# A final norm's gain as one row of 4 KB spread by TensorE, in place of five broadcast transfers

### What does this kernel compute?

```python
def _rmsnorm(x, g):
    xf = x.astype(jnp.float32)
    out = xf * lax.rsqrt(jnp.mean(xf * xf, axis=-1, keepdims=True) + EPS)
    return (out * g.astype(jnp.float32)).astype(x.dtype)
...
    for e in range(N_EXPERTS):
        a = x @ w1[e] + b1[e]
        glu = jnp.minimum(a[:, ::2], SWIGLU_LIMIT)
        lin = jnp.clip(a[:, 1::2], -SWIGLU_LIMIT, SWIGLU_LIMIT)
        act = glu * jax.nn.sigmoid(SWIGLU_ALPHA * glu) * (lin + 1)
        out = out + combine[:, e:e + 1] * (act @ w2[e] + b2[e])
...
    y_prompt = _rmsnorm(h_p, norm_final)
    y_sample = _rmsnorm(h_s, norm_final)
```

### Which lines change?

The row of norm_final goes in one transfer of 4 KB to partition 0 of the end place. GpSimd writes a row of ones. In the last pair, before step t = 6, TensorE multiplies ones by the row into PSUM banks 6, 7 and 5; ScalarE copies them to `gfin` and `gfin_q`, and VectorE waits for these copies instead of the transfers. Two semaphores of the end became one.

```diff
+        ones_f = route[0:1, 552:680]
...
+        gfin_row = fin3[0:1, 0, :]
...
             def load_end(c):

                 sp.wait_ge(w_used, (c * PAIRS + PAIRS - 1) * LOADS + 2)
-                sp.dma_start(gfin, norm_final.unsqueeze(0).to_broadcast([P, D])).then_inc(gfin_in, 16)
-                for g in range(4):
-                    sp.dma_start(gfin_q[32 * g:32 * g + 32], norm_final[g * D // 4:(g + 1) * D // 4].unsqueeze(0)
-                                 .to_broadcast([32, D // 4])).then_inc(gfin_in, 16)
+                sp.dma_start(gfin_row, norm_final.unsqueeze(0)).then_inc(gfin_in, 16)
...
+            pool.wait_ge(count_step, 1)
+            pool.memset(ones_f, 1.0).then_inc(pool_parts, 1)
...
+                if last:
+                    act.wait_ge(gfin_ps, c + 1)
+                    for half in range(2):
+                        act.activation(gfin[:, half * HALF:(half + 1) * HALF], ps[:, 6 + half, :], ACT.Copy)
+                    act.activation(gfin_q, ps[:, 5, 0:D // 4], ACT.Copy).then_inc(gfin_sb, 1)
                 act.wait_ge(ohgT_ps, n + 1)
...
-                dve.wait_ge(gfin_in, c * 80 + 80)
+                dve.wait_ge(gfin_sb, c + 1)
...
+            def spread_gfin(c):
+
+                pe.wait_ge(gfin_in, c * 16 + 16)
+                pe.wait_ge(pool_parts, 5)
+                for half in range(2):
+                    mm(ps[:, 6 + half, :], ones_f, gfin_row[:, half * HALF:(half + 1) * HALF], start=True, stop=True)
+                for g in range(4):
+                    last = mm(ps[32 * g:32 * g + 32, 5, 0:D // 4], ones_f[:, 0:32],
+                              gfin_row[:, g * D // 4:(g + 1) * D // 4], start=True, stop=True)
+                last.then_inc(gfin_ps, 1)
...
                 for t, banks in order:
+                    if last and t == 6 and banks[0] == 0:
+                        pe.wait_ge(added, before + 2)
+                        spread_gfin(c)
                     if t % 2 == 0 and banks[0] == 0:
                         slot = [landed(pe, c, p, t + e) for e in range(2)]
```

More of the change, by code:

```diff
@@ L310, in build_step @@
             sem(n) for n in ("b_ps", "end_ps", "end_added", "fsq_sb", "fbias_sb", "frt_sb", "stored")]
-        fmul_sb, fleft_sb = [sem(n) for n in ("fmul_sb", "fleft_sb")]
+        fleft_step = sem("fleft_step")
+        gfin_ps, gfin_sb = sem("gfin_ps"), sem("gfin_sb")
         STEPS = [(c, l) for c in range(2) for l in range(LEVELS)]
@@ L971, in finish @@
                 if first:
-                    act.wait_ge(fmul_sb, 1)
+                    act.wait_ge(fleft_step, 1)
                     act.wait_ge(fbias_sb, 4)
                     act.activation(fin3[:, 1, 0:HALF], fin3[:, 1, 0:HALF], ACT.Copy,
-                                   scale=frstd[:, 1:2]).then_inc(fleft_sb, 1)
-                    act.wait_ge(fleft_sb, 1)
+                                   scale=frstd[:, 1:2]).then_inc(fleft_step, 1)
+                    act.wait_ge(fleft_step, 2)
                     act.dma_start(y_prompt[0, P:2 * P, 0:HALF], fin3[:, 1, 0:HALF]).then_inc(out_done, 16)
@@ L1441, in finish @@
                     dve.wait_ge(end_added, 2)
-                    dve.tensor_tensor(fin3[:, 1, 0:HALF], h3[:, 1, 0:HALF], gfin[:, 0:HALF], ALU.mult).then_inc(fmul_sb, 1)
+                    dve.tensor_tensor(fin3[:, 1, 0:HALF], h3[:, 1, 0:HALF], gfin[:, 0:HALF], ALU.mult).then_inc(fleft_step, 1)
                 for i in range(2):
```

### What did one profiled run look like?

One profiled execution on the slowest core, in us unless ns is written; L12 is line 12 of the kernel. 1 busy time (PEld: TensorE's weight loads), 2 busy tenths in 40 slices (PEclk: granted clock), 3 DMA queues, 4 the chain that ended last, 5 costly groups with the idle time before them and its releaser, 6 DMA issues.

```text
span 1107.4 us, 12108 instructions
## 1 busy us (share of the span) xinstructions
PE 1052.6 (95%) x5229; PEld 469.6 (42%) x5229; DVE 260.5 (24%) x523; ACT 172.9 (16%) x417; POOL 30.9 (3%) x67
## 2 busy tenths in 40 slices
PE   8999999999999999999999899898998899899986
PEld 6767856343433434343433334242434343433322
DVE  4745544112121202020202011121212020202013
ACT  3562023010101111010101102020201010101102
POOL 6000022000000000000000000000000000000000
PEclk9999999999999999999999899999999999999999
DMA  9942896999999999999999999999999999999994
GB/s 304 358 175 76 298 365 234 396 410 429 426 428 427 429 426 428 428 428 427 428 427 426 429 428 427 428 427 428 428 427 428 428 427 426 428 428 426 428 420 165
DMA packets 52265, 431.94 MB, mean 390 GB/s; under 512 B 5350, under 2 KB 16302, under 8 KB 26768
## 3 DMA queue, kind: packets, MB, share of 16 engines
q1 hardware_dynamic: 50144, 428.52, 93.1%
q0 software_dynamic: 608, 2.04, 0.6%
q10 hardware_dynamic: 1456, 0.57, 0.2%
HBM read 427.63 MB, written 3.48 MB: 389 GB/s over the span
## 4 chain that ended last, share of the span: by engine, by line
PE 64%; DMA 34%; issue 1%; DVE 1%; ACT 1%; ACTq 0%; SPq 0%; DVEq 0%
DMA ring<-in_expert_w 33%; PE ps L2034 29%; PE ps L2090 9%; PE ps L1617 5%; PE ps L1956 3%; PE ps L1930 3%; PE ps L1598 3%; PE ps L1761 2%; PE ps L1633 2%; PE ps L1703 1%; PE ps L1769 1%; PE ps L1940 1%; PE ps L1860 1%; PE ps L2009 1%; PE ps L2062 0%
## 5 line engine op out<-in xcount | busy, mean ns | idle before, releaser
L2034 PE MATMUL ps<-ring,mem 128*64 128x512 f32 x2040 | 461.2, 599 | 21.6 <-DMA ring<-in_expert_w 21.6
L2034 PEld LDWEIGHTS ps<-ring,mem 128*64 128x64 f32 x2040 | 146.3, 137 | 302.9 <-issue 300.5
L2090 PE MATMUL ps<-ring,mem 128*64 128x512 f32 x1024 | 223.9, 594 | 4.4 <-ACT mem L921 3.7
L1411 DVE TENSOR_TENSOR mem<-mem,ps 128x1024 f32<-128x1024 f32 x30 | 36.6, 1222 | 455.3 <-PE ps L1956 421.1
L2090 PEld LDWEIGHTS ps<-ring,mem 128*64 128x64 f32 x1024 | 72.5, 137 | 144.0 <-issue 136.4
L926 ACT ACTIVATE mem<-ps 128x264 f32<-128x264 f32 x16 | 6.3, 391 | 443.1 <-PE ps L2009 443.0
L1930 PEld LDWEIGHTS ps<-mem 128*128 128x128 f32 x600 | 65.4, 173 | 13.4 <-issue 12.2
L1930 PE MATMUL ps<-mem 128*128 128x128 f32 x600 | 70.1, 276 | 0.0
L1617 PE MATMUL ps<-ring 128*128 128x266 f32 x256 | 60.3, 391 | 0.0
L1956 PE MATMUL ps<-mem 128*128 128x512 f32 x120 | 60.0, 620 | 0.0
L1617 PEld LDWEIGHTS ps<-ring 128*128 128x128 f32 x256 | 47.6, 190 | 11.0 <-issue 3.1
(11 more groups left out here) (306 smaller groups left out, 576.5 us busy)
## 6 DMA issues: line engine op xcount, KB each, us to landing
ring<-in_expert_w SPq DMA_DIRECT2D x180, 2048.0 KB, 39.7
ring<-in_expert_w SPq DMA_DIRECT2D x17, 1024.0 KB, 28.1
ring<-in_w_in SPq DMA_DIRECT2D x6, 2048.0 KB, 21.7
ring<-in_expert_w SPq DMA_DIRECT2D x12, 512.0 KB, 10.2
ring<-in_w_in SPq DMA_DIRECT2D x2, 1024.0 KB, 8.7
ring<-in_state_rec SPq DMA_DIRECT2D x4, 512.0 KB, 10.5
ring<-in_w_out SPq DMA_DIRECT2D x1, 2048.0 KB, 14.6
ring<-in_w_out SPq DMA_DIRECT2D x2, 1024.0 KB, 6.3
```

The lines of the kernel that those rows point to most:

```text
L1411: dve.tensor_tensor(h3[:, m], h3[:, m], ps[:, 4 + 2 * m:6 + 2 * m, :].rearrange("p a n -> p (a n)"), ALU.add)\
L2034: done = mm(ps[CAP * e:CAP * e + CAP, b, :], xgT3[:, t, CAP * e:CAP * e + CAP], w_late[:, col - 2 * D:col - 2 * D + HALF] if first and (t, ...
L2090: done = mm(ps[CAP * e:CAP * e + CAP, 4 + half, :], actT3[:, 4 * v + t, CAP * e:CAP * e + CAP], ring[:, slot[e], col:col + HALF], start=(v ...
```

### How fast was the old version?

| what | value |
|---|---|
| time, median of 3 runs | 1109.6 us (1108.56 to 1109.88) |
| span of the profiled execution | 1107.4 us |
| PE (TensorE) busy | 1052.6 us, 95% |
| mean rate of the transfers | 390 GB/s |
| chain that ended last | PE 64%, DMA 34% |
| last product of the second weight matrices ends | 1094.20 us |
| VectorE's first add of the end (L1425) | 1095.37 us |
| last small product (L1977) | 1098.53 us, 0.24 us long |

### Faster or slower?

Run time went up by 1.9%.

The changed kernel takes 1129.11 us (median of 5 runs, 1128.4 to 1129.77) against 1109.06 us of the kernel before measured beside it (5 runs): a ratio of 1.0186, 95% interval 1.0176 to 1.0197. It is 20.05 us slower. The profiled execution has a span of 1127.3 us, against 1107.4 before.

The account below looks back on a forecast made before the run. The transfer queue was taken to set the pace until 1071.98 us, then a chain of products and vector steps. 16.2 + 2.6 - 1.1 + 2 = 19.7 us on 1109.6 gave 1129 us, range 1124 to 1135.

Parts of the forecast that it names:

- the change removes nothing from the path: End of last pair: norm_final lands at 1085.4, VectorE needs it about 1095; removing 0.64 MB of traffic gives the end nothing.
- the products would meet a row not yet there: Before step t = 6, last pair: row issued at 1072.39 earliest, landing about 1084.6; TensorE stands from 1068.4 until then.
- the small transfer would not slip past the backlog: SyncE's queue behind the weight loads: 32 KB transfers took 13.0 us there; the row should land at about 1084.6.
- The strongest way to the other side: Row lands some 2 us after issue, stall mostly hidden: near 1114 us, or 1109 if there before 1068; no separate chance.
- the row might come still later: End of last pair: row lies on a transfer engine still working at 1090, giving about 1134 us; no separate chance.
- a stall of 16.2 us: Before step t = 6 of the last pair: TensorE stands from 1068.4 until the row lands about 1084.6, adding 16.2 us.
- 2.6 for the products: Behind the stall: two products of 512 columns, 1.98 us, and four quarter ones, 0.64 us, together adding 2.6 us.
- an old wait of 1.1 for weights: Before 1071.98 in the last pair: the existing 1.1 us wait is absorbed, so it is subtracted.
- 2 for the slow clock behind it: After the stall: TensorE restarts at the lower of its two clock levels, estimated to add 2 us.

### Why was the prediction right?

**The main cause.** The kernel became slower because TensorE waits for norm_final before step 6 of the last pair, while SyncE issues that row behind all its weight loads. The row was issued at 1072.09 us, TensorE was there at 1068.29 and went on at 1083.25: 14.96 us of standing, on the chain that sets the end. With the row issued at 1050.93 from another queue and everything else kept, the kernel took 1111.94 us instead of 1129.11. With the late row kept and the products moved to where it has landed, it took 1112.08 us. Each alone gives back 17 of the 20 us.

**That the change removes nothing from the path** held by the traces, though no run takes the old broadcast away and changes nothing else. Its 0.64 MB stood behind the last weights, and VectorE first used them at 1095.4 us. The forecast had them landed at 1085.4, ten us earlier; that holds for the first of the five transfers alone. The last of the other four was issued at 1079.1 us and took 15.0, the longest of them, so all five were there only at 1094.1. The old broadcast was off the path by 1.3 us and not by ten. In the kernel before, the last wait for weights that moved the chain ended at 1071.98, before norm_final was issued at 1072.39. The two kernels without the stall (row issued early, spread moved late) are still slower than before, at 1.0027 and 1.0031.

**That the products would meet a row not yet there** was the core of the forecast, read from the order of the program. The change altered the size of the transfer, not its place in SyncE's stream, and the new reader stands 27 us earlier than the old one (1068.3 against 1095.4). It held.

**That the small transfer would not slip past the backlog.** The strongest way to the other side was a row that lands 2 us after its issue. In the queue of the weights the 4 KB took 11.2 us from issue to use. The old transfers of 32 KB had taken 12.8 to 15.0. With the row issued at the same moment on the idle queue, TensorE went on after 4.3 us. So this small transfer was fast in the queue that held nothing before it, and not in the other.

**That the row might come still later** (about 1134 us, if it lay on a transfer engine that works until 1090) did not happen. The row was there by 1083.25, when the engines had begun to run out of work (share busy 0.79 from 1082, 0.51 from 1084), while others worked on until about 1090. The forecast had no ground on which to say which engine would carry the row; that it was one of the early ones was luck.

**The sizes.** The forecast added a stall of 16.2 us, 2.6 for the products, less an old wait of 1.1 for weights that the stall would cover, and 2 for the slow clock behind it: 19.7 us. Measured is 20.05. The stall was 14.96, 1.2 less than forecast, because the row landed at 1083.25 or earlier and not at 1084.6. The products for the spread are 2.47 us at full clock, near the 2.6. The wait for weights of 1.1 us vanished as forecast. The term that was sized too low is the clock: 2 us forecast, 3.7 found. From the restart at 1083.25 to the end of the next 16 records of weight products at 1093.6 it took 10.4 us; with the stall filled by extra products, so that the clock stayed at 1.00, the same work took 6.7 us (1084.80 to 1091.5), and the kernel 1125.12 us, 4.0 less. Of these 3.7 us, 2.2 fall to the spread itself (4.68 us against 2.47), 0.3 to the turning of the gates and 1.2 to the weight products behind them: the forecast put its 2 us at nothing in particular and took the spread at full clock. The terms as measured give 15.0 + 2.5 - 1.1 + 3.7 = 20.1 us. The two errors, 1.2 too much and 1.7 too little, nearly cancelled, which is luck and not skill; either alone would have left the time in the range of 1124 to 1135. That the forecast of 1129 us is met within 0.1 us is luck once more: it was added to 1109.6 us for the kernel before, which measured 1109.06 beside the changed one.

**Left open.** The kernel with the row issued early is 2.9 us (interval 1.9 to 4.0) above the one before, where the products explain 1.4 (2.5 less the old wait of 1.1). The row on the other queue at the late time gave 1124.19 us, 3.4 us more than the one execution of it that was profiled (1120.77), and no trace shows what the slower ones did.

### What carries over to other kernels?

When data that were needed last get a new reader, look up where their transfer is issued, and not only how big it is. In a queue kept full of weights even 4 KB took 11 us here. Two cures each gave back 17 of the 20 us: to put the reader behind that landing, or to issue the row 21 us earlier on the other queue. The other queue alone, at the late time, gave back 5 us. A stall of TensorE can cost more than its length, here 15.0 us of standing and 3.7 us of slow clock behind it. Traffic that runs behind the last awaited load is not on the path as long as nothing waits for it, and how near it is to the path is read from the landing of its last transfer, not its first.

### What was not expected of the hardware?

- Products of one partition (a row of ones against a row of data) were once followed by the low clock although TensorE had not stood for 9.8 us. Where the spread was placed at 1085.19 us, the granted clock went from 1.00 to 0.50 by 1088, with PE busy since 1077.34, and the next 32 records took 8.45 us instead of 7.09. With the same products at 1070.78 us, and at 1084.80 us in the kernel whose stall was filled, the clock stayed at 1.00. So it doesn't follow each time, and no run shows that these products are the cause. That PE is "busy" in the page thus doesn't promise the full clock. The Trainium skill, page "TensorE: Matmul & The Clock Gate", section "Part 1: The HAM clock gate (the "warmup" mystery)", puts the low level down to how busy the array has been; this trace has it with the engine's busy share at 100%.
- The low clock also follows much shorter waits. The kernel before stood 2.61 us ahead of 628.38 us, and its clock was at 0.50 from 628 to 634. The changed kernel stood 1.95 us ahead of 833.51 us, and its clock fell only at 835, with TensorE already at work again, and was back by 839.
- A transfer of 4 KB took 11.2 us from issue to use in the queue of the weights (10.7 in the kernel with the filled stall), and 4.3 us in the idle queue of ScalarE at the same moment, with the transfer engines at full rate at the issue in both.
